# Another order of the weight units in fused feed-forward blocks, and the first plain product ahead of the last dense unit

### Which function is being tuned?

```python
D_MODEL, SEQ, DEPTH = 2048, 256, 2
D_FF = -(-8 * D_MODEL // (3 * 256)) * 256          # 5632

def swiglu(h, w_gate, w_up, w_down):
    return (jax.nn.silu(h @ w_gate) * (h @ w_up)) @ w_down

for layer in range(DEPTH):
    ...
    x = x + rms_norm(m.astype(x.dtype), norm_mix_post[layer])
    h = rms_norm(x, norm_ffn_pre[layer])
    f = swiglu(h, ffn_w_gate[layer], ffn_w_up[layer], ffn_w_down[layer])
    x = x + rms_norm(f.astype(x.dtype), norm_ffn_post[layer])
```

### Which lines change?

The two dense gate units swap places (g3 first) and spread out: g2 now stands between P7 and P4, and u2 comes ahead of u3. The two Silu activations of a body and the products that they gate move behind the first down additions and the next body's P1. In each layer's first body, P1 is computed ahead of the last unit of the head and is numbered so; that unit's number goes up by one. The low halves of all four left sums and the forming of P5 are placed anew around it.

```diff
-ENTRIES = ("P1", "P5", "P3", "P6", "g2", "P2", "P7", "P4", "u3", "g3", "u2", "d0", "d1", "d2", "d3")
-LOADS = ("u1", "u0", "g0", "g2", "g1", "u3", "g3", "u2", "d0", "d1", "d3", "d2")
+ENTRIES = ("P1", "P5", "P3", "P6", "g3", "P2", "P7", "g2", "P4", "u2", "u3", "d0", "d1", "d2", "d3")
+LOADS = ("u1", "u0", "g0", "g3", "g1", "g2", "u2", "u3", "d0", "d1", "d3", "d2")
...
+        if self.first:
+            self.u["P1"] = u - 1
...
-    tasks = []
+    def ahead_of(slot, before, lead):
+        return range(ahead(before, lead), min(ahead(slot.u, lead), body.u["P5"]))
+
+    tasks, before = [], slots[0].u - 1
     for i, s in enumerate(slots):
-        last = len(slots) - 1 - i
+        if i == len(slots) - 1:
+            tasks.append(Task("first_product", src=body))
         tasks += half(s, 0)
-        tasks += [hi(u) for u in range(ahead(s.u - 1, HI_LEAD), min(ahead(s.u, HI_LEAD), body.base + 1))]
-        tasks += [lo(u) for u in range(ahead(s.u - 1, LO_LEAD), min(ahead(s.u, LO_LEAD), body.base + 1))]
-        if last == 1:
-            tasks += [Task("form", src=body, what="P5"), hi(body.base + 1), lo(body.base + 1)]
-        if last == 0:
-            tasks += [left("S1"), left("S3")]
+        tasks += [hi(u) for u in ahead_of(s, before, HI_LEAD)] + [lo(u) for u in ahead_of(s, before, LO_LEAD)]
+        before = s.u
+        if i == len(slots) - 2:
+            tasks += [left("S1"), left("S3"), left("S2"), left("S4")]
+        if i == len(slots) - 1:
+            tasks += [Task("form", src=body, what="P5"), hi(body.u["P5"]), lo(body.u["P5"])]
         tasks += half(s, 1) + s.post
-    return tasks + [left("S2"), left("S4")]
+    return tasks
...
+        head[-1].u += 1
...
 # ScalarE, one body
                 high("P3")
                 high("P6")
-                high("g2")
                 copy_first()
-                block_hi(body)
+                high("g3")
                 high("P2")
                 high("P7")
+                high("g2")
+                block_hi(body)
                 high("P4")
+                high("u2")
+                copy_fifth()
                 high("u3")
-                high("g3")
-                high("u2")
                 high("d0")
-                silu_low()
-                copy_fifth()
                 high("d1")
                 high("d2")
                 high("d3")
+                high_next("P1")
+                silu_low()
                 silu_high()
-                high_next("P1")
                 high_next("P5")
...
 # TensorE
+            def first_product(body):
+                single(body.u["P1"], product1, *rows(0, 0), True, True)
...
                         if name == "P1":
                             if not body.first:
                                 pe.wait_ge(copied[0], body.index)
-                            formed(body, name, product1, rows(0, 0), True, True)
+                                first_product(body)
...
 # VectorE, one body
                 form(body, "P6")
                 low("P3")
                 low("P6")
-                low("g2")
+                low("g3")
                 form(body, "P7")
                 second()
                 low("P2")
                 form(body, "P4")
                 low("P7")
+                low("g2")
                 low("P4")
+                block_lo(body)
+                low("u2")
+                third()
+                corner("g", 0, spare[0], spare[0])
                 low("u3")
-                third()
-                low("g3")
-                low("u2")
-                corner("g", 0, spare[0], spare[0])
                 low("d0")
-                block_lo(body)
+                corner("u", 0, spare[1], spare[1])
                 low("d1")
-                corner("u", 0, spare[1], spare[1])
                 corner("u", 1, spare[3], spare[3])
+                low("d2")
                 corner("g", 1, spare[2], spare[2])
-                gated(0)
-                gated(1)
                 add(0)
-                low("d2")
                 low("d3")
                 add(1)
                 low_next("P1")
+                gated(0)
                 form_next("P5")
+                gated(1)
                 add(2)
                 low_next("P5")
                 add(3)
```

More of the change, by code:

```diff
@@ L1257, in single, with rows @@
                 mm.then_inc(unit_done, 1)
+            def rows(kg, t):
+                return [b[:, kg * KT:(kg + 1) * KT, t * P:(t + 1) * P] for b in (h_hi, h_lo)]
+            def first_product(body):
+                single(body.u["P1"], product1, *rows(0, 0), True, True)
             def transposes(e, pieces):
@@ L1305, in task_of @@
                         transposes(task.e, quarter(task.e, src, task.t))
+                elif task.kind == "first_product":
+                    first_product(task.src)
                 elif task.kind == "tile_unit":
@@ L1387, in down_operand @@
                     transposes(e + t, quarter(e + t, tok, t))
-                def rows(kg, t):
-                    return [b[:, kg * KT:(kg + 1) * KT, t * P:(t + 1) * P] for b in (h_hi, h_lo)]
                 def open_bank(body, name, column, t):
```

### Where does the old version spend its time?

The page is one execution under the profiler, slowest core; times in us unless marked ns, Lnnn a source line. Parts: engine busy times, 40 slices in busy tenths (PEclk is TensorE's granted clock), DMA queues, the critical chain, the costliest instruction groups (busy, mean ns, idle before and its releaser), DMA issues.

```text
span 2232.6 us, 26301 instructions
## 1 busy us (share of the span) xinstructions
PE 2202.4 (99%) x10011; PEld 1812.0 (81%) x10011; DVE 1688.6 (76%) x1680; ACT 1176.9 (53%) x1330; POOL 309.9 (14%) x253
## 2 busy tenths in 40 slices
PE   8999999999999999999999999999999999999998
PEld 6888888788888888888787888787788888888886
DVE  5587467788888888888746555777888888888886
ACT  6677545545554444454655555546454444444543
POOL 0851001200000000000121001003000000000001
PEclk9999999999999999999999999999999999999999
DMA  8545444466564445664564545455565445565543
GB/s 306 184 162 172 167 132 151 170 226 226 189 225 174 172 171 205 222 226 152 177 214 137 170 151 169 170 169 191 196 219 186 173 171 204 208 226 204 211 170 113
DMA packets 213883, 416.52 MB, mean 187 GB/s; under 512 B 12328, under 2 KB 14976, under 8 KB 213248
## 3 DMA queue, kind: packets, MB, share of 16 engines
q1 hardware_dynamic: 213040, 414.29, 53.0%
q10 hardware_dynamic: 720, 0.56, 0.1%
HBM read 412.73 MB, written 2.10 MB: 186 GB/s over the span
## 4 chain that ended last, share of the span: by engine, by line
PE 92%; DVE 3%; DMA 2%; issue 1%; ACT 1%; SPq 1%; ACTq 0%; POOLq 0%; POOL 0%; DVEq 0%
PE acc L1241 69%; PE acc L1254 12%; PE tp L1264 2%; PE sc L1254 2%; PE pv L1254 2%; DMA raw<-in_ffn_w_gate 1%; PE sc L1344 1%; DVE w_lo L1499 1%; PE pv L1373 1%; PE sc L1340 1%; DMA raw<-in_ev_w_in 1%; PE pv L1368 1%; ACT w_hi L909 0%; DMA yacc<-in_x_T 0%; PE sc L1323 0%
## 5 line engine op out<-in xcount | busy, mean ns | idle before, releaser
L909 ACT ACTIVATE w_hi<-raw 128x2048 fp32r<-128x2048 f32 x321 | 612.9, 1915 | 454.8 <-DVE raw L1512 93.4
L1499 DVE TENSOR_TENSOR w_lo<-raw,w_hi 128x2048 fp32r<-128x2048 f32 x321 | 735.8, 2303 | 134.8 <-ACT w_hi L909 92.3
L1241 PE MATMUL acc<-w_hi,h_hi 128*128 128x512 f32 x1576 | 431.5, 396 | 4.4 <-ACT h_hi L955 2.7
L1241 PE MATMUL acc<-w_hi,h_lo 128*128 128x512 f32 x1576 | 423.3, 390 | 1.6 <-DVE h_lo L1537 1.4
L1241 PE MATMUL acc<-w_lo,h_hi 128*128 128x512 f32 x1576 | 422.6, 390 | 1.1 <-DVE w_lo L1499 1.1
L1241 PEld LDWEIGHTS acc<-w_hi,h_lo 128*128 128x128 f32 x1576 | 295.9, 188 | 64.9 <-DVE h_lo L1537 2.7
L1241 PEld LDWEIGHTS acc<-w_lo,h_hi 128*128 128x128 f32 x1576 | 296.0, 188 | 64.1 <-DVE w_lo L1499 1.6
L1241 PEld LDWEIGHTS acc<-w_hi,h_hi 128*128 128x128 f32 x1576 | 291.1, 188 | 64.6 <-issue 6.7
L1241 PE MATMUL acc<-w_hi,y_hi 128*128 128x512 f32 x832 | 224.5, 392 | 0.7 <-ACT y_hi L1113 0.7
L1241 PE MATMUL acc<-w_lo,y_hi 128*128 128x512 f32 x832 | 222.6, 389 | 0.0
L1241 PE MATMUL acc<-w_hi,y_lo 128*128 128x512 f32 x832 | 222.5, 389 | 0.0
(11 more groups left out here) (250 smaller groups left out, 2315.6 us busy)
## 6 DMA issues: line engine op xcount, KB each, us to landing
raw<-in_ffn_w_gate SPq DMA_DIRECT2D x56, 1024.0 KB, 5.3
raw<-in_ffn_w_up SPq DMA_DIRECT2D x56, 1024.0 KB, 6.7
raw<-in_ffn_w_down SPq DMA_DIRECT2D x56, 1024.0 KB, 10.3
raw<-in_od_w_in SPq DMA_DIRECT2D x48, 1024.0 KB, 5.1
raw<-in_ev_w_in SPq DMA_DIRECT2D x37, 1024.0 KB, 5.2
raw<-in_ev_w_out SPq DMA_DIRECT2D x16, 1024.0 KB, 5.1
gx<-in_ffn_w_up SPq DMA_DIRECT2D x16, 1024.0 KB, 7.0
queries<-in_ffn_w_up SPq DMA_DIRECT2D x16, 1024.0 KB, 7.2
```

Of the source, the lines that this page charges most:

```text
L909: act.activation(w_hi[u % HI][:, :, :], raw[place.buf][:, :, :], ACT.Copy).then_inc(hi_done, 1)
L1241: mm = pe.matmul(acc[n % 2][t][:, :], operand(lhs, a, k, t), w[:, k, :], start=first and k == 0 and j == 0, stop=last and k == KT - 1 and ...
L1499: dve.tensor_tensor(w_lo[u % LO][:, :, :], raw[plan.place[u].buf][:, :, :], w_hi[u % HI][:, :, :].bitcast(F32), ALU.subtract).then_inc(lo_ ...
```

### How fast was the old version?

| | before |
|---|---|
| median of 3 runs | 2231.12 us |
| the profiled execution's own time | 2234.35 us |
| its span in the trace | 2232.6 us |
| TensorE matmul (PE) busy | 2202.4 us (99%) |
| TensorE weight load (PEld) busy | 1812.0 us (81%) |
| VectorE (DVE) busy | 1688.6 us (76%) |
| ScalarE (ACT) busy | 1176.9 us (53%) |
| GpSimd (POOL) busy | 309.9 us (14%) |
| chain that ended last | PE 92%, DVE 3%, DMA 2%, issue 1%, ACT 1% |
| granted TensorE clock, mean | 0.997 of full |

### What happened to the run time?

The edit hardly moved the run time (+0.16%).

| | before | after |
|---|---|---|
| median of 20 runs each | 2231.9 us | 2235.64 us |
| lowest to highest | 2230.0 to 2235.81 us | 2234.4 to 2237.72 us |
| ratio after / before, 95% interval | | 1.0016, 1.0009 to 1.0022 |
| profiled execution's own time, span | 2234.35, 2232.6 us | 2236.55, 2234.8 us |
| PE busy | 2202.4 us | 2204.9 us (99%) |

The change makes the kernel about 3.6 us slower (0.0016 of 2231.9; the interval is 2.0 to 4.9 us). 2235.9 us was forecast.

The account below looks back on a forecast made before the run. The prediction took the tensor engine to bound the kernel, with zero change in the steady blocks and 2 x 2.4 = 4.8 us lost at the handovers: 2231.1 + 4.8 = 2235.9 us, between 2233.0 and 2239.0.

Parts of the forecast that it names:

- The steady blocks neither gain nor lose: Twenty feed-forward blocks: TensorE busy all 64.00 us, weight halves ready a microsecond or more ahead, so zero change.
- The handover from the dense head to the first block is bound by a serial chain: Last dense head unit to first block, once per layer: a serial chain from g0's landing lies behind TensorE's waits.
- P1, the product that needs g0, ahead of the last dense unit puts one more low half into that chain: Handover: engines working in order must treat g0 first, so the last unit's low half, 2.29 us, falls into the chain.
- The loss is 2 x 2.4 = 4.8 us: Both layers' handovers: the chain's end, which releases P3, comes 2.2 to 2.6 us later, once per layer.
- The time itself: Whole kernel: 2231.1 + 4.8 = 2235.9 us, expected between 2233.0 and 2239.0.
- The chances: Whole kernel: faster 0.08, within 0.2% 0.42, slower 0.50.
- The strongest way in which the forecast would have failed: Handovers: g0 landing some 2.5 us earlier in both layers, or VectorE finding that slack elsewhere, would give 2231.1 us.

### Why the prediction came out right, and where its size was off

The forecast was a loss of 4.8 us, from 2231.1 to 2235.9 us, and the kernel takes 2235.64 us. The main cause is the one that was named: with P1 ahead of the last dense unit, the chain of preparations that starts in each layer when weight tile g0 lands has one low half more in it, and takes 19.15 us instead of 16.95. The steps of the forecast, one by one:

- **The steady blocks neither gain nor lose: held.** TensorE is busy 64.00 of 64 us in each block before and after, and with the new block order alone the kernel took 2232.94 us beside 2232.86 us, a ratio of 0.9999 (0.9990 to 1.0008). In the traces of the kernels before and after, the stretches between and behind the two handovers agree within 0.2 us; the two handovers together are 4.78 us longer.
- **The handover from the dense head to the first block is bound by a serial chain, which starts when weight tile g0 lands: held.** ScalarE rounds g0 to its high half, VectorE makes its low half (what the rounding left over), forms a difference of tiles, splits the left sums (left operands of the new block's products, added up by GpSimd), and so on to the low half of P3, the third of the new block's products. From VectorE's first low half on, this chain took 16.95 to 16.96 us or 19.15 to 19.16 us in all traces of kernels whose g0 is loaded at its old place, whatever the waits of TensorE were in between. g0 did keep its place: in layer 0 ScalarE begins with it 0.49 us before TensorE is done with the unit ahead of the last one in the kernel before, and 0.51 us in the kernel after (1.89 and 1.75 us in layer 1).
- **P1, the product that needs g0, ahead of the last dense unit puts one more low half into that chain: held, and this is the main cause.** VectorE takes its work in order, so the last unit's low half, which was made before g0 landed while VectorE idled, now comes behind P1's. The chain went from 16.95 to 19.15 us, 2.20 us in each layer, 4.4 us in all. With P1 moved but the blocks in their old order the kernel took 2235.66 us, 1.0013 of before (1.0004 to 1.0022), and its chain 19.15 us. With P1 still moved but the last unit's weights prepared first, the chain was 16.95 us and the time 2232.37 us, 0.9997 of before (0.9988 to 1.0006), where the change as made stands at 1.0016 (1.0009 to 1.0022).
- **The loss is 2 x 2.4 = 4.8 us, from a delay of 2.2 to 2.6 us in each layer: if anything too large.** The runs say 3.6 us, 2.0 to 4.9, so 4.8 lies just inside. The chain grew by 2.20 us, the lower end of the forecast: one low half, as two of them one behind the other take 4.49 us and one alone 2.29. Nothing was added by the four left sums, which are in the chain in both orders, and no run shows a reason for the 2.6. What remains between 4.4 and 3.6 us lies within the interval. A part of it may be TensorE's clock (below): with the old order of the head, the passes behind P3's wait ran slow in three of four handovers traced, and in the two kernels whose chain is 19.15 us in one of four. That is too few to call it shown.
- **The time itself, 2235.9 us against 2235.64: partly luck.** The base of the forecast, 2231.1 us from three runs, is 0.8 us under the 2231.9 us of twenty, and the loss was put at 4.8 us where the two medians are 3.7 us apart; the two errors nearly cancel.
- **The chances.** A loss of more than 0.2% was given 0.50 and a change within 0.2% 0.42. The ratio of 1.0016 falls within 0.2%, the less favoured of the two.

The strongest way in which the forecast would have failed, slack found by VectorE or an earlier g0, did not occur in the change. Made by hand both work. The slack is the one found above, by preparing the last unit's weights ahead of P1's, which took the loss away. With g0 loaded ahead of the two tiles that are needed later, the changed kernel took 2230.23 us, 0.9988 of before (0.9979 to 0.9997), although only about half of the 13 us expected from it came: beside GpSimd's sums the chain grew to 20.43 and 21.56 us.

### What carries over to other kernels?

When a unit is pulled forward, pull forward what its helpers must do only if its data have landed; an engine that works in order will otherwise hold finished work of others behind a transfer. Look for the engine that idles ahead of the transfer (VectorE for 9.5 us here) and keep in that gap whatever does not need the data. Count the length of the chain from the landing to the unit released last: moving waits from one unit to another (9.1 us in two places before, 10.3 us in five after) says little, one more link of 2.20 us in the chain of each layer is the loss.

### What did the runs show of the hardware?

**Short waits were followed by half the clock.** Granted clock of TensorE (PEclk, the third column from the right) of the kernel before in layer 1, in the end of P3's wait with its first slow passes, in the slow passes and behind them:

```profile
1568.00:1570.00 2.00, 1.06 (x3) 0.87 (x4) 2.00 (x2) 2.00 (x2) 0.00 (x0) 0.62 0.00 0
1570.00:1572.00 2.00, 2.00 (x6) 1.59 (x5) 2.00 (x2) 2.00 (x5) 0.00 (x0) 0.53 0.00 0
1572.00:1574.00 2.00, 2.00 (x10) 1.66 (x9) 2.00 (x2) 1.69 (x1) 0.00 (x0) 1.00 0.00 0
```

In the kernel after, layer 1, a whole row stands at 0.50, that is 1.2 of 2.4 GHz; a pass of four matmuls then shows 1.91 instead of 1.07 us:

```profile
1572.00:1574.00 2.00, 2.00 (x6) 1.52 (x6) 2.00 (x2) 2.00 (x2) 0.00 (x0) 0.50 0.00 0
```

In the kernel before it happened behind waits of 1.2 and 2.7 us a few microseconds apart. From P3's release to the next dense unit the kernel before took 1574.97 - 1568.94 = 6.03 us in layer 1 and 444.92 - 440.21 = 4.71 us in layer 0, with the same waits or longer ones; the kernel after took 6.30 and 4.71 us, and the kernel before with the new block order alone 6.28 and 6.31 us. So the same wait may cost 1.3 to 1.6 us more or not. The Trainium skill, "TensorE: Matmul & The Clock Gate", section "Part 1: The HAM clock gate", says that the array runs at 1.2 GHz after inactivity and at 2.4 GHz once activity has been sustained; these rows agree on the two levels.

In the kernel after, layer 0, the slow passes fell in P5 instead, ahead of P3, where the chain hid them: P3 then waited 0.22 us, and its chain is 19.15 us as in layer 1.

```profile
434.00:436.00 2.00, 2.00 (x6) 1.56 (x7) 2.00 (x3) 0.00 (x0) 0.00 (x0) 0.59 0.00 0
436.00:438.00 2.00, 2.00 (x9) 1.60 (x8) 2.00 (x2) 0.57 (x1) 0.00 (x0) 0.55 0.00 0
```

**VectorE and GpSimd slowed each other.** With g0 loaded first, in layer 1, two low halves beside GpSimd's sums took 5.80 us instead of 4.49, the split of one left sum 1.77 instead of 0.68, and two of GpSimd's additions 3.34 and 3.22 instead of 1.28 and 1.29 us. The Trainium skill, "SBUF — State Buffer", section "Who interferes with whom", says that a VectorE instruction with two SBUF inputs contends with a GpSimd instruction that reads SBUF, that their shared port pair is an exclusive lock, and that the order of issue decides who blocks. These numbers agree: the additions grow by 1.9 to 2.1 us, nearly the length of one low half (2.29 us), and the pair of low halves by 1.31 us, about one addition.

The same shows in the steady blocks, without moving the time. In one block of layer 1 of the kernel before:

```profile
1664.69 2.29 DVE L1499 TENSOR_TENSOR w_lo<-queries,w_hi 128x2048 fp32r<-128x2048 f32 x1
1664.82 3.31 POOL L2004 TENSOR_TENSOR rgx<-rgx 128x512 f32<-128x512 f32 x1
```

and of the kernel after:

```profile
1659.56 1.29 POOL L2017 TENSOR_TENSOR rgx<-rgx 128x512 f32<-128x512 f32 x1
1660.41 2.59 DVE L1512 TENSOR_TENSOR w_lo<-raw,w_hi 128x2048 fp32r<-128x2048 f32 x1 [1.77 <-ACT w_hi L916]
```

GpSimd's two additions in a block took 5.36 us before, where the second starts just after a low half of VectorE has started. In the new order they take 2.58 to 2.60 us in 14 of 15 blocks, and 4.52 us in the other. In the block shown the low half now starts while the addition runs, and it is the low half that takes longer, 2.59 instead of 2.29 us. VectorE's busy time in this block goes from 53.92 to 54.31 us.
